# TensorE's attention step behind instead of ahead of the product in gate and up slots

### Which function is being tuned?

```python
def swiglu(h, w_gate, w_up, w_down):
    return (jax.nn.silu(h @ w_gate) * (h @ w_up)) @ w_down

def sb_attend(q, k, v, q_pos, k_pos):
    z = jnp.einsum('bqhd,bkhd->bhqk', q, k) * (HEAD_DIM ** -0.5)
    mask = k_pos[None, :] < q_pos[:, None]
    log_stay = jnp.where(mask, jax.nn.log_sigmoid(-z), 0.0)
    log_after = lax.cumsum(log_stay, axis=3, reverse=True) - log_stay
    w = jnp.where(mask, jnp.exp(jax.nn.log_sigmoid(z) + log_after), 0.0)
    return jnp.einsum('bhqk,bkhd->bqhd', w, v)

xp = xp + mix(rmsnorm(xp))                 # layer 0: attention heads and a gated group
xp = xp + swiglu(rmsnorm(xp), ...)         # its feed-forward network
```

### What was edited?

In slots that hold a single group of kind gate or up, TensorE's program issues the attention step after the product and the side work. Other slots (down, output projection, slots without a product) keep the attention step in front. The programs of ScalarE, VectorE, GpSimd and the DMA queues stay as they are.

```diff
                 gs, at = S["groups"], S["at"]
                 if no == FIRST_DENSE:
                     pe.wait_ge(sem("kv_used"), kv_taken(len(TOKS)))
-                for i in at:
+                for i in at if len(gs) != 1 or G[gs[0]]["kind"] not in ("gate", "up") else []:
                     at_pe(pe, i)
                 side = side_pe(pe, S)
                 for n, g in enumerate(gs):
...
                     dense_pe(pe, g)
                 for _ in side:
                     pass
+                for i in at if len(gs) == 1 and G[gs[0]]["kind"] in ("gate", "up") else []:
+                    at_pe(pe, i)
                 for h in S["os"]:
                     out_sum(pe, h)
```

### Where does the old version spend its time?

The page is one execution under the profiler, slowest core; times in us unless marked ns, Lnnn a source line. Parts: engine busy times, 40 slices in busy tenths (PEclk is TensorE's granted clock), DMA queues, the critical chain, the costliest instruction groups (busy, mean ns, idle before and its releaser), DMA issues.

```text
span 2516.0 us, 39537 instructions
## 1 busy us (share of the span) xinstructions
PE 2433.8 (97%) x16058; PEld 2215.0 (88%) x16058; DVE 1151.4 (46%) x1990; ACT 861.0 (34%) x1234; POOL 1225.3 (49%) x766
## 2 busy tenths in 40 slices
PE   8999989899999999999999999899999999999998
PEld 6999967688789788999999888788888979999998
DVE  6799568756521422534444316443543142223223
ACT  5323345654532423222222434132234243121213
POOL 5456422533365646434344658344445565444544
PEclk9999989899999999999999999999999999999999
DMA  6229775353255543444444332555552223322222
GB/s 179 91 71 328 253 194 133 91 155 109 72 164 160 175 150 99 136 139 133 132 138 123 87 98 85 165 154 159 154 159 84 79 75 118 91 78 85 77 83 72
DMA packets 413923, 322.46 MB, mean 128 GB/s; under 512 B 86752, under 2 KB 370336, under 8 KB 412592
## 3 DMA queue, kind: packets, MB, share of 16 engines
q1 hardware_dynamic: 406656, 292.07, 40.0%
q0 software_dynamic: 5936, 26.69, 2.7%
q10 hardware_dynamic: 1152, 1.18, 0.1%
HBM read 258.78 MB, written 61.10 MB: 127 GB/s over the span
## 4 chain that ended last, share of the span: by engine, by line
PE 87%; DVE 5%; POOL 2%; ACT 2%; issue 2%; DMA 2%; SPq 1%; POOLq 0%; DVEq 0%; ACTq 0%
PE ps L259 26%; PE ps L261 26%; PE ps L260 26%; PE ps L757 1%; PE ps L773 1%; DVE sa L715 1%; PE ps L1637 1%; PE ps L1631 1%; PE ps L1612 1%; POOL wlo L253 1%; PE ps L744 1%; PE ps L747 1%; DVE fbuf L345 1%; SPq L1581 1%; DMA bt<-dBT 1%
## 5 line engine op out<-in xcount | busy, mean ns | idle before, releaser
L253 POOL TENSOR_TENSOR wlo<-raw,whi 128x1024 fp32r<-128x1024 f32 x332 | 806.9, 2434 | 763.2 <-ACT whi L249 761.6
L259 PE MATMUL ps<-hB,whi 128*128 128x320 f32 (+1 forms) x1792 | 534.6, 298 | 4.0 <-POOL lB L1803 3.2
L260 PE MATMUL ps<-lB,whi 128*128 128x320 f32 (+1 forms) x1792 | 531.4, 297 | 0.0
L261 PE MATMUL ps<-hB,wlo 128*128 128x320 f32 (+1 forms) x1792 | 531.4, 297 | 0.0
L249 ACT ACTIVATE whi<-raw 128x1024 fp32r<-128x1024 f32 x332 | 346.9, 1053 | 521.0 <-PE ps L261 393.7
L1305 DVE TENSOR_TENSOR fb<-ps,ab 128x512 f32<-128x512 f32 (+2 forms) x156 | 83.6, 536 | 867.1 <-PE ps L261 788.0
L259 PE MATMUL ps<-hA,whi 128*128 128x512 f32 x896 | 357.5, 399 | 3.4 <-DVE xA L1316 1.8
L259 PE MATMUL ps<-rh,whi 128*128 128x320 f32 (+2 forms) x1032 | 343.9, 333 | 10.5 <-DVE xA L1316 5.4
L260 PE MATMUL ps<-lA,whi 128*128 128x512 f32 x896 | 350.7, 391 | 0.0
L261 PE MATMUL ps<-hA,wlo 128*128 128x512 f32 x896 | 350.4, 391 | 0.0
L259 PEld LDWEIGHTS ps<-hB,whi 128*128 128x128 f32 x1792 | 341.1, 190 | 6.8 <-POOL lB L1803 3.7
(11 more groups left out here) (315 smaller groups left out, 3502.7 us busy)
## 6 DMA issues: line engine op xcount, KB each, us to landing
raw<-in_ffn_w_gate SPq DMA_DIRECT2D x88, 512.0 KB, 4.0
raw<-in_ffn_w_up SPq DMA_DIRECT2D x88, 512.0 KB, 3.8
raw<-in_ffn_w_down SPq DMA_DIRECT2D x88, 512.0 KB, 3.3
raw<-in_ssm_w_glu SPq DMA_DIRECT2D x32, 512.0 KB, 3.9
raw<-in_ab_w_in SPq DMA_DIRECT2D x20, 512.0 KB, 4.5
raw<-in_ab_w_out SPq DMA_DIRECT2D x16, 512.0 KB, 3.9
bt<-dBT SPq DMA_DIRECT2D x16, 512.0 KB, 3.9
tm<-dT SPq DMA_DIRECT2D x16, 512.0 KB, 4.2
```

What stands on the lines that cost most here:

```text
L253: pool.tensor_tensor(wlo[:, slot(t), :], raw[:, t % 2, :], whi[:, slot(t), :].bitcast(F32), ALU.subtract).then_inc(sem("w_lo"), 1)
L259: pe.matmul(out, wh, rh, start=first, stop=False)
L260: pe.matmul(out, wh, rl, start=False, stop=False)
L261: return pe.matmul(out, wl, rh, start=False, stop=last)
```

### How fast was the old version?

| | before |
|---|---|
| median of three runs | 2518.35 us (2518.02 to 2519.06) |
| the profiled execution's own time | 2517.76 us |
| its span | 2516.0 us |
| TensorE matmul busy | 2433.8 us, 97% |
| VectorE, ScalarE, GpSimd busy | 1151.4, 861.0, 1225.3 us |
| share of TensorE in the chain that ended last | 87% |
| TensorE busy from 440 to 480 us, granted clock | 28.57 of 40 us, 0.79 |
| TensorE busy from 500 to 700 us | 197.5 of 200 us |

### Did it help?

About level: a run takes 0.17% more time than it did.

The changed kernel takes 2522.36 us (median of 12 runs, 2519.43 to 2524.09) where the kernel before, beside it, takes 2517.97 us (2516.64 to 2519.87). The ratio is 1.0017, 95% interval 1.0009 to 1.0025: slower by 4.4 us, between 2.3 and 6.3. The profiled execution took 2522.76 us, its span is 2521.0 us. It was already 0.94 us behind before the change acts: the norm's sum of squares on TensorE begins at 449.37 us, at 448.43 us in the trace before.

A forecast was written before the change was run, and what follows sets the result against it. TensorE was taken to bound the kernel from 500 to 700 us. Back-to-back waits of 3.4 us plus 3.5 us in the first gate slot made 6.9 us, nothing given back: 2525 us, range 2520.5 to 2530.

The forecast's parts named there:

- The first gate slot: First gate slot: the norm sets the product's end, the step comes on top and the slow clock lasts longer; 3.5 us.
- The back-to-back steps: Four places where up meets down: second step's scores wait for ScalarE's second sigmoid; 0.1 to 1.4 us each, 3.4 in all.
- I credit nothing: 500 to 700 us: four waits for VectorE, 2.5 us, seem between two down slots with unchanged order; no gain counted.
- The way to the other side: First gate product fills TensorE's 5.67 and 1.5 us waits as the norm comes earlier: about 2514.5 us; chance of faster 0.07.

### Why was the prediction right, and where it was not?

**The main cause.** The kernel became slower by 4.4 us (2.3 to 6.3) because of the first of the 22 attention steps that the change moves. In the first gate slot the product is paced by the norm, whose last tile GpSimd finishes 24.74 us behind the start of the norm's sum of squares (24.76 us before). An attention step ahead of the product ran while TensorE would have waited for the norm; behind the product, the step is added to the path. In the trace this slot loses 3.61 us. The runs agree: with all gate and up slots but this one changed the kernel took 2517.84 us beside 2517.89 before, and with the whole change, but this one step set between the fourth and the fifth of the product's eight tiles, 2517.94 beside 2518.19.

**The first gate slot: right, in mechanism and size.** The prediction said that the norm sets the end there, that the step comes on top, and that the clock stays low longer: 3.5 us. It lost 3.61. When TensorE was fed, between the norm's tiles, with matmuls that add to no result, the clock was at full speed at the step, and the next slot's product came 3.11 instead of 4.49 us behind the norm's last tile. By these two traces 2.23 us are the step's own work and 1.38 us the slow clock. The whole times don't settle this split: the fed kernel was slower than the kernel before by 0.5 to 5.0 us. From 470 to 480 us the granted clock was 0.64 with TensorE busy for 8.83 of 10 us, and 1.00 before the change with 10.00. The Trainium skill (TensorE: Matmul & The Clock Gate, "What's actually happening") says that the throttled clock is the default and that activity releases it. The traces agree in that the clock was the lower one where TensorE waited for the norm's tiles, and the full one where it had work without a gap.

**The back-to-back steps: right in kind, too large.** Where an up slot meets a down slot, the second step's scores wait for ScalarE's second sigmoid, as forecast. The prediction took 3.4 us at four places; the trace has 2.26 us at three (0.58, 0.63 and 1.05).

**The step that failed: "I credit nothing".** The prediction read the four waits for VectorE, 2.5 us, as lying between two down slots, whose order is unchanged, and took them as fixed. They fell to 0.6 us. Three of them do lie there: 0.66, 0.25 and 1.35 us, which became 0, 0.21 and 0.40. The fourth, 0.22 us, lies ahead of a gate slot's product, in a step that the change moves. Between the down slots the order was unchanged, but not when GpSimd works beside VectorE. In the down slot ahead of such a wait VectorE runs a scan between evictions. GpSimd's weight cuts are subtractions that leave the low part of a weight tile. In the kernel before, two of them run on end, 662.04 to 666.80 us, and the second, from 664.4 us, covers 1.99 us of the scan:

```profile
662.04 4.76 POOL L253 TENSOR_TENSOR wlo<-raw,whi 128x1024 fp32r<-128x1024 f32 x2
...
664.81 3.08 DVE L715 TENSOR_TENSOR_SCAN sa<-sa 128x512 f32<-128x512 f32 x1
```

In the kernel after, a second step stands ahead of that slot's product, so the product, and VectorE's work behind it, start later against the cuts: the product 1.84 us behind the first cut's start, not 0.90 us ahead of it. The second cut now begins 1.35 us ahead of the scan instead of 0.4, and covers 1.05 us of it (the last line is a scan with no cut beside it):

```profile
669.86 2.40 POOL L253 TENSOR_TENSOR wlo<-raw,whi 128x1024 fp32r<-128x1024 f32 x1 [1.77 <-ACT whi L249]
...
671.21 2.12 DVE L715 TENSOR_TENSOR_SCAN sa<-sa 128x512 f32<-128x512 f32 x1
...
675.79 1.28 DVE L715 TENSOR_TENSOR_SCAN sa<-sa 128x512 f32<-128x512 f32 x1
```

Without a cut beside it the scan takes 1.28 us. It was 1.80 us longer where it overlapped the cut by 1.99 us, and 0.84 us longer where it overlapped by 1.05 us. At the wait of 0.66 us it is the same: the scan there, of 384 columns, took 2.77 us with 1.95 us of overlap and 2.07 us with 1.24. The Trainium skill (SBUF — State Buffer, "Who interferes with whom") says that VectorE and GpSimd share a pair of ports under an exclusive lock. The two overlaps agree with that, as the cut, which had begun first, kept its 2.4 us. So the back-to-back places cost 2.26 us and about 1.9 of it came back. That the shorter overlap is the reason is read from the traces; no run changed it by itself. That the rest of the change costs little is measured: at most 1.5 us with all slots but the first changed, and 0.4 us in that run's trace.

**The sum.** The prediction added 3.5 and 3.4 to 6.9 us; with the terms as they came it is 3.61 + 2.26 - 1.9, about 4.0 us, beside 4.4 us measured (2.3 to 6.3). The direction and the range held. The middle of the forecast, 6.9 us or 0.27%, was too high: measured are 0.17%, with an interval of 0.09% to 0.25%.

**The way to the other side.** The prediction's way to a faster kernel was that the first gate product fills the 5.67 and 1.5 us that TensorE waited ahead of it, because the norm comes earlier. The waits did get filled, but the norm came at the same time to 0.02 us, so filling them only moved the waits between the product's tiles.

### What carries over to other kernels?

When two pieces of work on an in-order queue change places, ask of each what releases its end: work that depends on nothing late belongs ahead of, or between, the parts of a product whose operands arrive piece by piece. The one slot that differs from the steady state can hold nearly the whole loss, so look at the first and the last of a repeated pattern apart. A wait that seems fixed because its own order is unchanged can still move with the engine beside it.

### What did the runs show of the hardware?

- In the two runs with the first gate slot alone changed, TensorE waited 1.70 us for ScalarE at the same place. Without feeding, the granted clock was 1.00 in the 5 us window that holds the wait. With feeding it was 0.89 in that window and 0.77 in the next. Keeping TensorE busy ahead of the wait did not keep the clock through it; what decides was not tried.
- VectorE's scan of 128x512 took 1.28 us alone and 3.08 us beside a weight cut of GpSimd that had begun 0.4 us ahead of it; the cut kept its 2.4 us. It also goes the other way. In the kernel before, GpSimd's subtraction of 128x512 began 0.16 us behind a scan, and it was the one that took longer, 2.14 us; in the kernel after, begun with no scan under way, it took 1.27 us:

```profile
659.79 1.22 DVE L715 TENSOR_TENSOR_SCAN sa<-sa 128x512 f32<-128x512 f32 x1
659.95 2.14 POOL L1282 TENSOR_TENSOR rl<-fb,rh 128x512 fp32r<-128x512 f32 x1 [4.83 <-DVE rh L1309]
...
662.32 1.27 POOL L1282 TENSOR_TENSOR rl<-fb,rh 128x512 fp32r<-128x512 f32 x1 [0.36 <-DVE rh L1309]
```
